# Gated feed-forward up stages split twice: 49 quarter products per gate and up tile, running sums in PSUM, part of the weight sums on GpSimd

## The chip, the cores and the metric

One Trainium2 chip, one of its eight cores. The metric is the device time of one execution in microseconds (us), all in fp32. Everything is one launch; weights and inputs come from the chip's memory (HBM).

## What is computed

Three blocks with a feed-forward network run one after the other on 512 tokens of width 1024. The first two have a gated network (w_ffn_gate, w_ffn_up of 1024 x 2816), the third a network with a short convolution. What the change touches is the gated one:

```python
f = rmsnorm(h, ln_ffn_pre[layer])                       # 512 x 1024
f = (silu(f @ w_ffn_gate[layer]) * (f @ w_ffn_up[layer])) @ w_ffn_down[layer]
h = h + rmsnorm(f, ln_ffn_post[layer])                  # layer = 0, 1
```

## The kernel before

The kernel is a list of phases. Each engine has its own instruction stream, written out by hand; semaphores order the streams. Weights come through a ring of four slots of 1 MB, filled by SyncE (SP): a slot's next load waits until TensorE has begun the last product that reads the slot (`half_done`).

`ffn_up` computes the two up products of one block in 11 **units**. A unit takes 256 columns of the first matrix (its tile t = 0, the gate) and 256 of the second (t = 1, the up tile); the hidden activations lie as (column, token). Each tile's product, 256 columns x 1024 x 512 tokens, is done by Strassen's scheme in Winograd's form: columns, contraction and tokens are halved, and 7 products (numbered p = 1 to 7) of sums of quarters take the place of 8. One product is 4 matmuls of a 128 x 128 weight block with 256 tokens. So a unit has 14 products or 56 matmuls, each product in a PSUM bank of its own, in the order `full_order` (p = 1, 2, 6, 5, 7, 4, 3, gate and up in turn).

What stands around them:

- VectorE (DVE) makes the sums of weight quarters for the next unit (`weight_sums`, L1732 to L1737, and `last_sums`, L1746: 8 instructions of 128x512), and adds the products up (`add`, L1760: 14 instructions of 128x256, one operand in PSUM). ScalarE (ACT) copies product 1 out of PSUM (L1687) and applies Silu (L1696). DVE multiplies gate and up halves (L1767).
- The down stage, `ffn_down`, uses the same scheme and needs sums of quarters of the hidden activations as its moving operand. `hidden_sums` makes them for each unit (`token_sums`, L1580 to L1583: 4 instructions of 128x256).
- In eight of the units, ACT squares a chunk (L261) and DVE adds it (L275) for another norm (`aside`).
- GpSimd (Pool) has nothing to do in these stages. It works in the residual updates (L432) and in the loop of the second block (L3237, L3246). In that loop its later steps wait (L3250) for DVE's products (L3150), though they read nothing that these write.

`ffn_down` has 28 products of 11 matmuls in four groups; its first two products begin before the last unit's hidden values are there (L1868), the rest is L1897. A group's weight sums are 4 instructions of 128x1408 on DVE (L1913 to L1920).

Of the kernel before, what the change touches and what calls it, by code (L numbers as in the profile page):

```python
# [1591 lines left out]

def ffn_up(k, name, nth, w1, w2, c1, c2, lead, conv=None, aside=None):
# [18 lines left out]
    def nth_of(order, u, *what):  # L1612
        return (nth * UNITS + u) * len(order) + order.index(what) + 1

    product = lambda u, p, t: nth_of(UP_ORDER, u, p, t)
    summed = lambda u, i, t: nth_of(UP_SUMS, u, i, t)
    copied = lambda u, t: 2 * (nth * UNITS + u) + t + 1
    added = lambda u, c, t: 2 * (len(ADDS) * (nth * UNITS + u) + ADDS.index(c)) + t + 1
# [210 lines left out]
def ffn_down(k, name, nth, w, post, up, aside=None):  # L1829
# [26 lines left out]

    def sync(k, sp):
        for g in range(G):
            for h, b in ((0, 0), (1, 0), (1, 1), (0, 1)):
                c = 256 * g + P * b  # L1860
                k.sp_stream.load(w[:, h, :, c:c + P], UNITS, P)

    def tensor(k, pe):
# [8 lines left out]
        for t, (p, what) in enumerate(early):  # L1872
            pe.wait_ge(k.up["added"], 2 * (len(ADDS) * ((nth + 1) * UNITS - 1) + ADDS.index("c22")) + t + 1)
# [1697 lines left out]
```

## Time and profile before

| | |
|---|---|
| time, median of 3 runs | 2575.21 us (2575.02 to 2578.98) |
| the profiled execution, its span | 2573.8 us |
| TensorE (PE) busy / weight loads (PEld) | 2460.1 us (96%) / 1922.6 us |
| DVE / ACT / Pool busy | 1364.2 / 519.6 / 127.6 us |
| the three up stages (1232 matmul records each) | 268.2, 269.2, 268.8 us |
| the three down stages | 133.7, 133.7, 134.0 us |

The span is read from the first to the last instruction of the profiled execution; it stands 1.4 us under the median of the runs. An fp32 matmul leaves two records in the trace, so a unit of 56 matmuls has 112, and 11 units have 1232. A line of a group of instructions has their count, then their busy time in us and the mean length of one in ns, then how long the engine stood idle before them and for whom.

### The profile page before, as it was taken

How to read it: one execution, taken by the hardware profiler on the slowest of the kernel's cores; microseconds unless marked ns; L12 is line 12 of the kernel's file. 1: busy time of each engine (PE TensorE's matmuls, PEld its weight loads, DVE VectorE, ACT ScalarE, POOL GpSimd, SP SyncE). 2: the span in 40 equal slices, each digit the busy share in tenths (PEclk: the TensorE clock that was granted, in tenths of full speed). 3: DMA queues.
4: the chain of work that ended last, by engine and by line, in shares of the span. 5: the costliest groups of instructions: out<-in, count | busy, mean ns of one | idle time of the engine just before them, and what ended most of it. 6: DMA issues, size and time to landing. Idle time of an engine off the chain costs nothing.

```text
span 2573.8 us, 45719 instructions
## 1 busy us (share of the span) xinstructions
PE 2460.1 (96%) x19672; PEld 1922.6 (75%) x19672; DVE 1364.2 (53%) x2613; ACT 519.6 (20%) x1046; POOL 127.6 (5%) x106
## 2 busy tenths in 40 slices
PE   8999999999999999999998999998889898999998
PEld 5945888888686548888885664557888746888887
DVE  5636555533454426555435465566666436787633
ACT  2121010000003421010001034224444223112101
POOL 0000000000000000000000000002222200000000
PEclk9999999999999999999999989999999998999999
DMA  5323332233222023232234210400000033223132
GB/s 171 123 84 129 99 98 67 78 90 111 67 66 67 1 66 119 78 98 81 75 90 145 74 33 2 120 1 3 4 4 4 4 112 117 67 98 99 52 84 78
DMA packets 222176, 190.31 MB, mean 74 GB/s; under 512 B 8711, under 2 KB 220072, under 8 KB 221976
## 3 DMA queue, kind: packets, MB, share of 16 engines
q1 hardware_dynamic: 221682, 187.29, 23.6%
q8 instruction: 157, 2.57, 0.4%
q14 instruction: 43, 0.35, 0.0%
q10 hardware_dynamic: 294, 0.09, 0.0%
HBM read 185.25 MB, written 2.10 MB: 73 GB/s over the span
## 4 chain that ended last, share of the span: by engine, by line
PE 90%; DVE 5%; issue 2%; ACT 1%; SPq 1%; POOL 1%; DMA 0%; POOLq 0%; DVEq 0%; ACTq 0%
PE psum L1676 31%; PE psum L1897 14%; PE psum L517 7%; PE psum L2780 6%; PE psum L1353 5%; PE psum L1349 4%; PE psum L1136 4%; PE psum L3335 2%; PE psum L1072 1%; PE psum L2787 1%; PE psum L2331 1%; PE psum L2349 1%; PE psum L539 1%; POOL sbuf L432 1%; PE psum L1115 1%
## 5 line engine op out<-in xcount | busy, mean ns | idle before, releaser
L1676 PE MATMUL psum<-sbuf 128*128 128x256 f32 x3696 | 806.0, 381 | 3.5 <-DVE sbuf L481 1.9
L1676 PEld LDWEIGHTS psum<-sbuf 128*128 128x128 f32 x3696 | 707.1, 191 | 102.1 <-issue 3.1
L1897 PE MATMUL psum<-sbuf 128*128 128x256 f32 x1716 | 370.9, 379 | 0.0
L1897 PEld LDWEIGHTS psum<-sbuf 128*128 128x128 f32 x1716 | 326.0, 190 | 44.3
L1760 DVE TENSOR_TENSOR sbuf<-sbuf,psum 128x256 f32<-128x256 f32 x462 | 177.6, 416 | 202.0 <-PE psum L1676 200.8
L2780 PE MATMUL psum<-sbuf 64*64 64x64 f32 (+1 forms) x5952 | 209.0, 223 | 29.9 <-DVE sbuf L3172 10.2
L2780 PEld LDWEIGHTS psum<-sbuf 64*64 64x64 f32 x5952 | 194.4, 136 | 43.5 <-issue 23.4
L517 PE MATMUL psum<-sbuf 128*128 128x512 f32 (+3 forms) x560 | 205.5, 524 | 0.3 <-issue 0.3
L517 PEld LDWEIGHTS psum<-sbuf 128*128 128x128 f32 (+2 forms) x560 | 104.5, 188 | 93.0 <-issue 87.0
L1933 DVE TENSOR_TENSOR sbuf<-sbuf,psum 128x256 f32<-128x256 f32 x84 | 34.0, 418 | 216.5 <-PE psum L1897 216.1
L432 POOL TENSOR_TENSOR sbuf<-sbuf 128x512 f32<-128x512 f32 x30 | 37.8, 1280 | 1885.9 <-DVE sbuf L418 1885.7
L1353 PE MATMUL psum<-sbuf 128*128 128x256 f32 (+2 forms) x536 | 122.3, 389 | 0.0
L1353 PEld LDWEIGHTS psum<-sbuf 128*128 128x128 f32 x536 | 99.1, 190 | 23.5 <-issue 3.2
L1349 PEld LDWEIGHTS psum<-sbuf 128*128 128x128 f32 x1008 | 113.8, 192 | 2.8 <-issue 2.4
L1136 PE MATMUL psum<-sbuf 128*128 128x512 f32 x256 | 114.3, 595 | 0.6 <-DVEq L622 0.6
L1349 PE MATMUL psum<-sbuf 128*128 128x128 f32 x1008 | 113.8, 275 | 0.0
L1696 ACT ACTIVATE sbuf<-sbuf 128x512 f32<-128x512 f32 x44 | 27.7, 630 | 399.9 <-DVE sbuf L1760 399.9
L3237 POOL TENSOR_TENSOR sbuf<-sbuf 128x512 f32<-128x512 f32 x60 | 75.0, 1274 | 547.4 <-DVE sbuf L3161 517.0
L1411 DVE TENSOR_TENSOR sbuf<-sbuf,psum 128x256 f32<-128x256 f32 (+1 forms) x119 | 53.4, 450 | 70.9 <-PE psum L1353 39.5
L1746 DVE TENSOR_TENSOR sbuf<-sbuf 128x512 f32<-128x512 f32 x66 | 44.4, 689 | 81.2 <-PE psum L1676 67.2
L1136 PEld LDWEIGHTS psum<-sbuf 128*128 128x128 f32 x256 | 46.8, 190 | 51.9 <-issue 51.2
L3172 DVE TENSOR_TENSOR sbuf<-sbuf,psum 128x256 f32<-128x256 f32 x120 | 47.5, 402 | 64.0 <-PE psum L2780 63.8
(281 smaller groups left out, 2653.7 us busy)
## 6 DMA issues: line engine op xcount, KB each, us to landing
sbuf<-in_w_mod_dram SPq DMA_DIRECT2D x24, 1024.0 KB, 5.1
sbuf<-in_w_ffn_gate_dram SPq DMA_DIRECT2D x22, 1024.0 KB, 5.5
sbuf<-in_w_ffn_up_dram SPq DMA_DIRECT2D x22, 1024.0 KB, 7.8
sbuf<-in_w_ffn_down_dram SPq DMA_DIRECT2D x32, 704.0 KB, 5.9
sbuf<-in_w_up_dram SPq DMA_DIRECT2D x22, 1024.0 KB, 7.4
sbuf<-in_w_out_dram SPq DMA_DIRECT2D x12, 1024.0 KB, 6.7
sbuf<-in_w_in_dram SPq DMA_DIRECT2D x12, 1024.0 KB, 5.6
sbuf<-in_w_down_dram SPq DMA_DIRECT2D x16, 704.0 KB, 6.4
```

What stands on the lines that cost most here:

```text
L432: pool.tensor_tensor(k.H[:, c, :], k.H[:, c, :], j.tmp[:, n % 3, :], ALU.add).then_inc(j.moved, 1)
L517: mm = pe.matmul(bank, w[:, q, c0:c0 + m], rhs(k0 + q), start=start and q == 0, stop=stop and q == kc - 1)
L1136: mm = pe.matmul(bank_of(b), tiles[b // 2][:, q, (b % 2) * P:(b % 2) * P + P], MIX[:, q, :], start=q == 0, stop=q == KD - 1)
L1349: mm = pe.matmul(self.bank(p)[:, t * P:(t + 1) * P], x[:, q, :], w[:, q, :], start=q == 0, stop=q == 3)
L1353: mm = pe.matmul(self.bank(p)[:, c0:c1], w[:, q, :], x[:, q, :], start=q == 0, stop=q == 3)
L1411: dve.tensor_tensor(out, base, flat(self.bank(p)), ALU.add).then_inc(self.added, 1)
L1676: mm = pe.matmul(bank, w[:, q, :], rhs[:, q, :], start=q == 0, stop=q == 3)
L1760: dve.tensor_tensor(out, base, bank_of(u, p, t), ALU.add).then_inc(s["added"], 1)
L1897: mm = pe.matmul(bank_of(g, p), wt[:, q, :], rhs_of[p][:, q, :], start=q == 0, stop=q == UNITS - 1)
L2780: mm = pe.matmul(out[h], lhsT[h], rhs[h], start=start, stop=stop)
L3237: pool.tensor_tensor(split(LOFF[lv]), split(GB[g % 2][:, :, 0, :]), both_level(lv), ALU.mult).then_inc(sems["loff"], 1)
L3335: mm = pe.matmul(block_bank(b), tiles[b // 2][:, q, (b % 2) * P:(b % 2 + 1) * P], MIX[:, q, :], start=q == order(b)[0], stop=q == order(b) ...
```

## The change

`ffn_up_quarters` takes the place of `ffn_up` in the two gated blocks; the third keeps `ffn_up`. Unit 0 of each stage stays as it was. In the other ten units the gate and up tile together are one product of 512 columns x 1024 x 512 tokens. It is halved twice: the outer scheme makes 7 products m of halves (m = 1, 2, 4 and 7 read a half of a tile as it is or after a difference, 5 and 6 read `S1`, `S2`), and each of those is 7 inner products p of quarters: 128 columns x 256 x 128 tokens, 2 matmuls each. So a unit has 49 quarter products, 98 matmuls of a 128 x 128 block with 128 tokens.

- The 7 inner products of one m lie side by side in a pair of PSUM banks as 7 x 128 = 896 columns. Where the outer scheme adds one m to another (6, 7 and 4 onto 1; `PAIR_A`), TensorE accumulates into the same columns, and ACT copies the running sum out after 1, 6, 7 and 4 (128x896). DVE adds 2, 5, 5 and 3 to those copies (`take`, 128x896, one operand in PSUM) and then does the inner scheme's additions for two of the four outer results at once (`combine`, 5 instructions, twice per unit).
- The weight sums: GpSimd makes `S1`, `S2`, `A11 - A21` and `A12 - S2` (128x1024 each) and the inner sums of m = 5 and m = 4 (128x256, 4 each); DVE makes the inner sums of m = 1 and 2 together, of 3 and 7 together (128x512, 4 each) and of 6 (128x256, 4).
- The inner sums of the moving operand are made once, in unit 0 (`turn_moving`, 12 instructions of 128x512 on DVE; `turn_last`, 4 of 128x256 on GpSimd).
- The sums of the hidden activations need room that the new buffers take. DVE now makes one difference per unit (`hidden_difference`, in all three up stages), and `ffn_down` makes two of the other three at its start (`first_sums`: 7 instructions of 128x1408 where 4 were), with its first group's products in another order.

```diff
+QUART_ORDER = (1, 2, 6, 5, 7, 3, 4)
+PARTS = (1, 2, 4, 5, 6, 7, 3)
...
+        for g in range(1, UNITS):
+            for m in QUART_ORDER:
+                wait_pair(g, m)
...
+                wait_halves(g, m)
+                out = 1024 * pair_of(g, m)
+                for p in PARTS:
+                    if p == 5:
+                        wait_sums(g, m)
+                    at = out + P * PLACE[p]
+                    for q in range(2):
+                        mm = pe.matmul(k.psum[:, at:at + P], weights(g, m, p, q), moving(m, p, q), start=q == 0 and p in (1, 2) and m in (1, 2, 5, 3),
+                                       stop=q == 1, skip_group_check=True)
...
+        def weight_sums(g, n):
+            m, then = ((1, 2), (6, None), (3, 7))[n]
...
+            dve.tensor_tensor(T(1), x(P), x(512 + P), ALU.add).then_inc(s["sum"], 1)
+            dve.tensor_tensor(T(3), x(0), x(P), ALU.subtract).then_inc(s["sum"], 1)
+            dve.wait_ge(s["sum"], done + 1)
+            dve.tensor_tensor(T(2), T(1), x(0), ALU.subtract).then_inc(s["sum"], 1)
+            dve.wait_ge(s["sum"], done + 3)
+            dve.tensor_tensor(T(4), x(512), T(2), ALU.subtract).then_inc(s["sum"], 1)
...
+            wait_product(dve, g, m)
+            dve.tensor_tensor(hold(g, to), hold(g, to), pair(pair_of(g, m)), ALU.add).then_inc(s["added"], 1)
...
+        for g in range(1, UNITS):
+            if g >= 2:
+                weight_sums(g, 1)
+                combine(g - 1, ("c12", "c21"), added(g - 1, "c12"))
+            take(g, "c11")
+            weight_sums(g, 2)
+            if g >= 2:
+                gated_products(g - 1)
+            take(g, "v2")
+            take(g, "c22")
+            combine(g, ("c11", "c22"), added(g, "c22"))
+            if g + 1 < UNITS:
+                weight_sums(g + 1, 0)
+            take(g, "c12")
...
+        for g in range(1, UNITS):
...
+            pool.tensor_tensor(S1, A21, A22, ALU.add).then_inc(s["pooled"], 1)
+            pool.wait_ge(s["pooled"], pooled(g, 1))
+            pool.tensor_tensor(S2, S1, A11, ALU.subtract).then_inc(s["pooled"], 1)
+            pool.tensor_tensor(A21, A11, A21, ALU.subtract).then_inc(s["pooled"], 1)
+            if g >= 2:
+                wait_product(pool, g - 1, 4)
+            own_sums(g, 5, 3)
...
+            wait_product(pool, g, 2)
+            pool.wait_ge(s["pooled"], pooled(g, 2))
+            pool.tensor_tensor(A12, A12, S2, ALU.subtract).then_inc(s["pooled"], 1)
+            wait_product(pool, g, 5)
+            own_sums(g, 4, 8)
...
-    order = [(0, 1)]
-    for g in range(G):
+    order = [(0, 1), (0, 2), (0, 7), (0, 3), (0, 6), (0, 4), (0, 5), (1, 1)]
+    for g in range(1, G):
...
-        ph.append(ffn_up(k, f"ffn_up{L}", L, k.a["w_ffn_gate"][L], k.a["w_ffn_up"][L], 0, 0, lead, aside=aside))
+        ph.append(ffn_up_quarters(k, f"ffn_up{L}", L, k.a["w_ffn_gate"][L], k.a["w_ffn_up"][L], 0, 0, lead, aside=aside))
```

TensorE's stream at the first gated up stage (a row is a line, an operation, its output's shape and how many follow each other). Before, from the end of the norm to the rest of the down stage:

```order
L318 MATMUL psum<-sbuf 32x128 x32
L2143 MATMUL psum<-sbuf 128x2 x8
L325 MATMUL psum<-sbuf 128x128 x4
L1676 MATMUL psum<-sbuf 128x256 x616
L1868 MATMUL psum<-sbuf 128x256 x22
L285 MATMUL psum<-sbuf 128x256
L1897 MATMUL psum<-sbuf 128x256 x286
```

Now:

```order
L318 MATMUL psum<-sbuf 32x128 x32
L2600 MATMUL psum<-sbuf 128x2 x8
L325 MATMUL psum<-sbuf 128x128 x4
L1945 MATMUL psum<-sbuf 128x256 x56
L2008 MATMUL psum<-sbuf 128x128 x980
L2307 MATMUL psum<-sbuf 128x256 x22
L285 MATMUL psum<-sbuf 128x256
L2338 MATMUL psum<-sbuf 128x256 x286
```

616 matmuls of 256 tokens became 56 of 256 (unit 0) and 980 of 128 (ten units of 98).

GpSimd's stream, with the semaphores that a row waits for. Before, its first rows; nothing of its stands between the residual updates (L432):

```order
L658 UNCONDITIONAL_BRANCH [waits barrier_Pool_Activation_PE_DVE_SP_gather]
L432 ISA [waits phase_end_scalar,phase_end_vector,phase_end_tensor]
L432 TENSOR_TENSOR sbuf<-sbuf 128x512 [waits phase_end_scalar,post_scaled,phase_end_vector,phase_end_tensor]
L432 TENSOR_TENSOR sbuf<-sbuf 128x512 [waits post_scaled] x4
L432 TENSOR_TENSOR sbuf<-sbuf 128x512 [waits phase_end_scalar,phase_end_vector,phase_end_tensor,post_scaled]
L432 TENSOR_TENSOR sbuf<-sbuf 128x512 [waits post_scaled] x4
```

Now, one of the ten units (the second; the others read the same):

```order
L2247 TENSOR_TENSOR sbuf<-sbuf 128x1024 [waits up_product,tile_landed2,tile_landed1]
L2249 TENSOR_TENSOR sbuf<-sbuf 128x1024 [waits up_pooled]
L2250 TENSOR_TENSOR sbuf<-sbuf 128x1024
L2217 TENSOR_TENSOR sbuf<-sbuf 128x256 [waits half_done]
L2218 TENSOR_TENSOR sbuf<-sbuf 128x256
L2220 TENSOR_TENSOR sbuf<-sbuf 128x256 [waits up_pooled]
L2222 TENSOR_TENSOR sbuf<-sbuf 128x256 [waits up_pooled]
L2258 TENSOR_TENSOR sbuf<-sbuf 128x1024 [waits up_pooled,up_product]
L2217 TENSOR_TENSOR sbuf<-sbuf 128x256 [waits up_product]
L2218 TENSOR_TENSOR sbuf<-sbuf 128x256
L2220 TENSOR_TENSOR sbuf<-sbuf 128x256 [waits up_pooled]
L2222 TENSOR_TENSOR sbuf<-sbuf 128x256 [waits up_pooled]
```

12 instructions per unit, 6144 elements per partition in all, both operands in SBUF.

DVE's stream in the middle of a unit. Before, from product 2 to the next unit's sums:

```order
L1746 TENSOR_TENSOR sbuf<-sbuf 128x4x128 [waits up_sum,up_product] x2
L1760 TENSOR_TENSOR sbuf<-sbuf,psum 128x256 [waits up_product,up_copied] x2
L1582 TENSOR_TENSOR sbuf<-sbuf 128x256
L1582 TENSOR_TENSOR sbuf<-sbuf 128x256 [waits dve_steps]
L1583 TENSOR_TENSOR sbuf<-sbuf 128x256 [waits dve_steps]
L1583 TENSOR_TENSOR sbuf<-sbuf 128x256
L1760 TENSOR_TENSOR sbuf<-sbuf,psum 128x256 [waits up_product,up_copied] x2
L1760 TENSOR_TENSOR sbuf<-sbuf,psum 128x256 [waits up_product,up_added] x2
L1732 TENSOR_TENSOR sbuf<-sbuf 128x512 [waits up_product,tile_landed3]
```

Now, from `gated_products` of the unit before to the next unit's sums of m = 1 and 2 (a row of 128x2x2x128 or 128x2x256 is 512 elements, one of 128x2x128 is 256):

```order
L2162 TENSOR_TENSOR sbuf<-sbuf 128x1024 [waits up_gated,up_added]
L1596 TENSOR_TENSOR sbuf<-sbuf 128x256 [waits dve_steps]
L2132 TENSOR_TENSOR sbuf<-sbuf,psum 128x896 [waits up_product,up_copied] x2
L2150 TENSOR_TENSOR sbuf<-sbuf 128x2x128 [waits up_added]
L2151 TENSOR_TENSOR sbuf<-sbuf 128x2x128
L2153 TENSOR_TENSOR sbuf<-sbuf 128x2x2x128 [waits up_added]
L2155 TENSOR_TENSOR sbuf<-sbuf 128x2x256 [waits up_added]
L2156 TENSOR_TENSOR sbuf<-sbuf 128x2x128
L2118 TENSOR_TENSOR sbuf<-sbuf 128x2x256 [waits up_product,tile_landed3]
L2119 TENSOR_TENSOR sbuf<-sbuf 128x2x256
L2121 TENSOR_TENSOR sbuf<-sbuf 128x2x256 [waits up_sum]
L2123 TENSOR_TENSOR sbuf<-sbuf 128x2x256 [waits up_sum]
```

Of the 14 adds with an operand in PSUM, 4 wider ones are left; the additions that they carried stand as instructions with both operands in SBUF. Counted over a whole unit, DVE has 24 such instructions now: 11 of 256 elements, 12 of 512, 1 of 1024.

## Rows read from the trace of the kernel before

**Rows 1.** The page: span, and busy time of each engine.
```profile
span 2573.8 us, 45719 instructions
PE 2460.1 (96%) x19672; PEld 1922.6 (75%) x19672; DVE 1364.2 (53%) x2613; ACT 519.6 (20%) x1046; POOL 127.6 (5%) x106
```
**Rows 2.** Busy time by stage: up and down, layer 0, then layer 1, then block two's up.
```profile
core 0: us, PE busy (x) PEld busy (x) DVE busy (x) ACT busy (x) POOL busy (x), PEclk, DMA share, GB/s
232.20:500.40 268.20, 268.12 (x1232) 235.16 (x1232) 154.16 (x326) 26.01 (x53) 0.00 (x0) 0.99 0.27 85
500.60:634.30 133.70, 133.66 (x622) 117.45 (x626) 47.48 (x65) 7.20 (x13) 0.00 (x0) 1.00 0.38 106
973.80:1243.00 269.20, 269.16 (x1232) 236.11 (x1232) 154.15 (x325) 26.03 (x53) 0.00 (x0) 0.99 0.26 83
...
2152.30:2421.10 268.80, 268.69 (x1232) 235.82 (x1232) 206.37 (x396) 59.62 (x93) 0.00 (x0) 0.99 0.25 82
```
**Rows 3.** Groups of instructions in the first up stage, 232.2 to 500.4 us, by shape.
```profile
L1676 PE MATMUL psum<-sbuf 128*128 128x256 f32 x1232 | 268.1, 381 | 0.9 <-DVE sbuf L481 0.9
...
L1760 DVE TENSOR_TENSOR sbuf<-sbuf,psum 128x256 f32<-128x256 f32 x153 | 59.0, 416 | 70.1 <-PE psum L1676 70.1
L1735 DVE TENSOR_TENSOR sbuf<-sbuf 128x512 f32<-128x512 f32 x22 | 15.2, 692 | 0.7
...
L1582 DVE TENSOR_TENSOR sbuf<-sbuf 128x256 f32<-128x256 f32 x20 | 8.4, 421 | 0.3
```
**Rows 4.** Groups over the whole span: matmuls of 128 tokens, 128x128 weights.
```profile
L1349 PE MATMUL psum<-sbuf 128*128 128x128 f32 x1008 | 113.8, 275 | 0.0
```
**Rows 5.** Groups over the whole span, DVE: other sizes.
```profile
L1582 DVE TENSOR_TENSOR sbuf<-sbuf 128x1024 f32<-128x1024 f32 x6 | 7.3, 1221 | 0.8 <-POOLq L622 0.4 <-ACTq L622 0.4
L3161 DVE TENSOR_TENSOR sbuf<-psum,sbuf 128x512 f32<-128x512 f32 x20 | 13.6, 681 | 4.5 <-PE psum L2780 3.5 <-PE psum L2787 0.8
L2762 DVE TENSOR_TENSOR sbuf<-sbuf 128x768 f32<-128x768 f32 x4 | 3.8, 958 | 0.1
L1915 DVE TENSOR_TENSOR sbuf<-sbuf 128x1408 f32<-128x1408 f32 x12 | 19.5, 1625 | 0.4
```
**Rows 6.** Groups over the whole span, GpSimd.
```profile
L3237 POOL TENSOR_TENSOR sbuf<-sbuf 128x512 f32<-128x512 f32 x60 | 75.0, 1274 | 547.4 <-DVE sbuf L3161 517.0 <-DVE sbuf L3150 30.4
L432 POOL TENSOR_TENSOR sbuf<-sbuf 128x512 f32<-128x512 f32 x30 | 37.8, 1280 | 1885.9 <-DVE sbuf L418 1885.7
```
**Rows 7.** Timeline of DVE in a unit: start us, us, instructions in a row.
```profile
420.60 1.28 DVE L1737 TENSOR_TENSOR sbuf<-sbuf 128x512 f32<-128x512 f32 x2
421.80 1.73 DVE L1760 TENSOR_TENSOR sbuf<-sbuf,psum 128x256 f32<-128x256 f32 x5
```
**Rows 8.** Timeline of a residual update: GpSimd beside DVE, one SBUF operand.
```profile
219.78 6.34 POOL L432 TENSOR_TENSOR sbuf<-sbuf 128x512 f32<-128x512 f32 x5 [219.34 <-DVE sbuf L418]
220.18 0.74 DVE L418 SCALAR_TENSOR_TENSOR sbuf<-sbuf,psum 128x512 f32<-128x512 f32 x1
220.84 0.68 DVE L426 TENSOR_TENSOR sbuf<-sbuf,psum 128x512 f32<-128x512 f32 x1
```
**Rows 9.** The second block's loop, 1756.6 to 2031.2 us: busy time, and two of DVE's groups.
```profile
1756.60:2031.20 274.60, 242.13 (x7946) 228.20 (x7945) 175.52 (x379) 110.13 (x236) 89.62 (x72) 0.98 0.02 4
...
L3144 DVE TENSOR_TENSOR sbuf<-sbuf 128x512 f32<-128x512 f32 x10 | 6.9, 692 | 10.7 <-ACT sbuf L3065 10.7
L3150 DVE TENSOR_TENSOR sbuf<-sbuf 128x512 f32<-128x512 f32 x10 | 6.9, 691 | 0.3
```
**Rows 10.** Timeline of that loop: the last product before a GpSimd burst, and the burst.
```profile
1827.34 0.69 DVE L3150 TENSOR_TENSOR sbuf<-sbuf 128x512 f32<-128x512 f32 x1
...
1828.11 3.73 POOL L3237 TENSOR_TENSOR sbuf<-sbuf 128x512 f32<-128x512 f32 x3 [5.44 <-DVE sbuf L3150]
```
**Rows 11.** Timeline at the start of the first down stage.
```profile
500.64 9.73 PE L1868 MATMUL psum<-sbuf 128*128 128x256 f32 x44 [0.26 <-issue]
...
506.82 1.62 DVE L1913 TENSOR_TENSOR sbuf<-sbuf 128x1408 f32<-128x1408 f32 x1 [2.87 <-DMA sbuf<-in_w_ffn_down_dram]
```

More of the change, by code:

```diff
@@ L1572 @@
 LAST_READ = {2: "c11", 6: "u2", 5: "c22", 7: "u3", 4: "c21", 3: "c12"}
-UP_SIGNALS = ("product", "sum", "act_sum", "copied", "added", "centred", "tapped", "gated", "hidden")
-DOWN_ORDER = (1, 2, 4, 6, 5, 7, 3)
+UP_SIGNALS = ("product", "sum", "act_sum", "copied", "added", "centred", "tapped", "gated", "hidden", "pooled")
 DOWN_SIGNALS = ("product", "sum", "copied", "added")
@@ L1610, in ffn_up @@
     bank_of = lambda u, p, t: k.bank[running(u, p, t) % 8][:, 0:N2]
[L1612 to L1618, printed above, removed]
-    conv_unit = lambda u, n: 4 * u + n
-    gated = lambda u, n: 2 * (UNITS * nth + u) + n
+    product = lambda u, p, t: base["product"] + len(UP_ORDER) * u + UP_ORDER.index((p, t)) + 1
+    summed = lambda u, i, t: base["sum"] + len(UP_SUMS) * u + UP_SUMS.index((i, t)) + 1
+    copied = lambda u, t: base["copied"] + 2 * u + t + 1
+    added = lambda u, c, t: base["added"] + 2 * (len(ADDS) * u + ADDS.index(c)) + t + 1
+    conv_unit = lambda u, n: 4 * u + n
+    gated = lambda u, n: base["gated"] + 2 * u + n
+    for what, n in (("product", len(UP_ORDER)), ("sum", len(UP_SUMS)), ("copied", 2), ("added", 2 * len(ADDS)), ("gated", 2)):
+        k.up_count[what] += n * UNITS
+    k.up_count["act_sum"] += 4
+    k.up_clear = [added(UNITS - 1, "c22", t) for t in range(2)]
     def tile(u, t):
@@ L1821, in vector @@
                 norm_add_one_vector(k, dve, aside, u - 1)
-        hidden_sums(UNITS - 1)
+        hidden_difference(k, dve, UNITS - 1)
     ph = Phase(name, sync=sync, tensor=tensor, vector=vector, scalar=conv_scalar if conv else scalar)
+    ph.soft = True
+    return ph
+QUART_ORDER = (1, 2, 6, 5, 7, 3, 4)
+PARTS = (1, 2, 4, 5, 6, 7, 3)
+PLACE = {7: 0, 4: 1, 5: 2, 1: 3, 2: 4, 6: 5, 3: 6}
+SPAN = len(PLACE) * P
+PAIR_A, PAIR_B, PAIR_C = (0, 3), 1, 2
+QUART_COPIES = ("one", "u2", "u3", "c21")
@@ L1833, in ffn_down @@
     k.plan += 16
-    M, s, G = k.M, k.down, KD // 2
+    M, s, G, up_clear = k.M, k.down, KD // 2, k.up_clear
     Y = view(M, A_Y, KD, S)
@@ L1858, in sync @@
         for g in range(G):
-            for h, b in ((0, 0), (1, 0), (1, 1), (0, 1)):
-                c = 256 * g + P * b
+            for what in tiles(g):
+                h, c = int(what[1]) - 1, 256 * g + P * (int(what[0]) - 1)
                 k.sp_stream.load(w[:, h, :, c:c + P], UNITS, P)
@@ L1872, in tensor @@
         for t, (p, what) in enumerate(early):
[L1873 removed]
+            pe.wait_ge(k.up["added"], up_clear[t])
             wait_tile(pe, 0, what)
@@ L1891, in tensor @@
                 wait_tile(pe, g, {1: "11", 2: "12", 4: "22"}[p])
-            else:
+            if g == 0:
+                pe.wait_ge(s["sum"], summed(0, {7: 1, 3: 4, 6: 5, 4: 6, 5: 7}[p]))
+            elif p in (6, 5, 7, 3):
                 pe.wait_ge(s["sum"], summed(g, {6: 2, 5: 4, 7: 4, 3: 4}[p]))
```

397 lines of the change are left out of this document (375 added, 22 removed).

## The prediction

> **What bounds the kernel now.** I read the stages first [rows 2]. In both gated up stages TensorE is busy all the time (268.12 of 268.20 us, 269.16 of 269.20 us), at a granted clock of 0.99 of 2.4 GHz; DVE is busy for 154 us of it, ACT for 26, GpSimd for none. The groups say the same [rows 3]: PE stood idle 0.9 us before the stage's 1232 records, while the adds on DVE waited 70.1 us for PE. So a unit is as long as its records: 268.1 / 11 = 24.37 us, 112 records of 0.2176 us. Nothing that shortens DVE's work there can gain, and work added to DVE is free up to some 10 us per unit. The two stages are 537 us of a span of 2573.8 us [rows 1]. All sums are made against that span, which stands 1.4 us under the median.
>
> **What TensorE gains.** Ten units of each stage go from 56 matmuls of 256 tokens to 98 of 128. The nearest rows are the 1008 records of 128 tokens with 128x128 weights [rows 4]: 113.8 / 1008 = 0.1129 us each, back to back. A unit is then 98 x 2 x 0.1129 = 22.13 us, 2.24 us less than 24.37; twenty units give 44.8 us. That is all there is to gain: the unit keeps 7/8 of its columns, and a little of it is lost since the short record costs more than half of the long one (0.1129 against 0.1088).
>
> **What the side engines must now do in 22.1 us.**
> GpSimd has 12 instructions per unit, 6144 elements, or 512 on average. The trace has 128x512 alone: 1.274 and 1.280 us [rows 6], five in a row in 6.34 us [rows 8]. If the length is a straight line in the size, whatever its fixed part, 12 instructions of 512 elements on average take 12 x 1.27 = 15.3 us.
> DVE has 24 instructions with both operands in SBUF: 11 of 256 at 0.421 us, 12 of 512 at 0.692 [rows 3], one of 1024 at 1.221 [rows 5]: 4.6 + 8.3 + 1.2 = 14.1 us by their lengths. Where they follow each other without a wait they start closer together (two of 512 in 1.28 us, so 0.60 apart; five of 256 in 1.73 us, so 0.34 [rows 7]): 3.7 + 7.2 + 1.1 = 12.1 us by their starts. Eight of ten units have one more of 256 for the side norm. The four `take`s have one operand in PSUM: 256 elements take 0.416 us [rows 3], 512 take 0.681 [rows 5], so 896 by the same line 1.08 us, 4.3 us per unit.
> Each engine alone fits: PE 22.1, DVE 16.5 to 18.8, GpSimd 15.3 us. So the question is whether DVE and GpSimd can work at the same time.
>
> **What the two cost each other.** Beside DVE instructions with one SBUF operand, nothing: during five GpSimd additions in a row DVE's took 0.74 and 0.68 us [rows 8], the same as elsewhere. Beside an instruction with two SBUF operands the trace has no row at all. In the loop of block two GpSimd is busy for 89.6 of 274.6 us, and the two product groups shown for 13.8 us; by chance they would have met for 13.8 x 89.6 / 274.6 = 4.5 us, and they never do [rows 9]. Five of GpSimd's bursts start just behind such a product, as the one at 1828.11, 0.08 us after the product's end at 1828.03 [rows 10]. The program's own wait (L3250) brings that about, so it is a hint that the two are kept apart, not a price. The price has two ends. At the lower one they don't touch: 0 us. At the upper one they take turns, each instruction shutting the other engine out: then a unit is at least GpSimd's 15.3 us plus DVE's 12.1 to 14.5 us (the side norm's 0.4 with it), 27.4 to 29.8 us, more than PE's 22.1 and more than the 24.37 of before.
> The residual update [rows 8] has the other kind of operand; the loop has the right kind and shows only separation. I take the end with turns, and of it the middle, 28.6 us per unit: the `take`s (4.3 us) can lie beside GpSimd and add nothing, and PE idles 6.5 us. Against 24.37 that is +4.2 us, over twenty units +85 us.
>
> The Trainium skill speaks against this change on that point. Its page "SBUF — State Buffer", section "Who interferes with whom", says that a VectorE instruction with two SBUF inputs contends with a GpSimd instruction that reads SBUF, since its second input comes through a read interface that they share, and that the one that comes second is held until the first is done. By that rule the sum is the one with turns; without it, the one without. No run here shows it yet.
>
> **The rest, at about nothing.**
> - Unit 0 keeps its 56 matmuls and gets 12 instructions of 512 more on DVE for the moving operand (12 x 0.60 = 7.2 us) and 4 short ones on GpSimd. DVE is busy some 14 us of that unit's 24.4 [rows 2], so PE covers them; without that cover up to 2 us per stage.
> - Three of four hidden sums leave DVE in all three up stages (3 x 0.42 us per unit). In the third stage PE is busy 268.69 of 268.80 us [rows 2], so nothing comes of it.
> - The down stage's first sums grow from 4 to 7 instructions of 1.62 us [rows 5], +4.9 us on DVE. PE has 44 records (9.73 us) of products 1 and 2 ahead [rows 11], while the weights are there 6.2 us after their start (506.82 against 500.64); then products 7 and 3 need the first and fourth of the seven. Each product takes 22 x 0.2176 = 4.8 us against 1.62 us for a sum, so each is ready in time, the first one barely. Without that cover 0 to 2 us per down stage. Behind them on DVE stand the side norm and the group's adds, which PE needs only seven banks later (some 33 us).
> - After the last unit come a copy, five additions, Silu, the product and the difference, some 7 us. PE has twenty chunks of the two early products to do, 20 x 2 x 0.2176 = 8.7 us, before it needs the last hidden values.
>
> **How it could go otherwise.**
> 1. *They don't touch (faster).* Nothing slows down in [rows 8], and DVE and GpSimd both fit into 22.1 us. Then PE sets the unit: 2573.8 - 44.8 + 1.4 = 2530 us, 2525 to 2545 with the waits named above. It holds if a stretch of the new stage shows DVE's 0.69 us instructions beside GpSimd's.
> 2. *They share in part (near the old time).* If DVE's two-operand instructions only stretch, say by half, while GpSimd is busy (15.3 of 22.1 us, 69%): 14.1 x 0.5 x 0.69 = 4.9 us more, DVE at 18.8 + 4.9 = 23.7 us becomes the bound, and with its own waits for products a unit is 23.7 to 25.5 us: -13 to +23 us, 2562 to 2598. It turns slower from the point where DVE passes 24.37 us.
> 3. *DVE's waits alone.* DVE has 22.1 - 18.8 = 3.3 us of slack; a `take` waits for its product, and the weight sums queued behind it are what PE waits for next. If these waits come to more than the slack, a unit is 23 to 24.4 us, the time 2548 to 2575. Before, the adds waited for 70.1 us over 11 units [rows 3] and PE lost nothing, since sums were made almost a unit ahead; now those of m = 3 and 7 are made inside the unit.
>
> **How the numbers follow.** Forecast, they take turns: 2573.8 + 85 + 1.4 = 2660 us; its own range is 27.4 to 29.8 us per unit, +61 to +109, with what the covers may cost up to 2690: 2635 to 2690. Chance 0.56, by the loop's hint [rows 10] against the undisturbed update [rows 8]. Rival 1 has 0.27, rival 2 0.12, rival 3 0.05. Both signs hold much of the chance, so the range reaches from the free case to the dear end of turns: 2525 to 2690. 0.2% is 5 us, about what a measurement of this kernel can tell from none. Faster: all of rival 1, a third of rival 2 and most of rival 3, 0.35; the same 0.05; slower 0.60.
>
> **What would show it.** In the gated up stages: L2008's records at 0.113 us and 22.1 us of PE per unit say the first step is right. With turns, PE's busy time falls to three quarters of the stage, its idle time ends on GpSimd and DVE sums (L2222, L2123), the stages last about 310 us, and DVE's or GpSimd's instructions are longer than their rows here or stand idle without a wait of the program. Without turns the stages last some 246 us with PE busy throughout. The forecast is wrong if 512-element instructions of DVE lie beside GpSimd's at 0.69 and 1.27 us.

## The result, and the profile after

The changed kernel takes 2700.2 us (median of 4 runs, 2696.4 to 2704.2) against 2575.1 us: ratio 1.048, 95% interval 1.047 to 1.049. It is slower, as forecast, and 10 us beyond the dear end of the range. The profiled execution spans 2702.3 us, 128.5 us more than the one of [rows 1].

Busy time by stage, to be held against [rows 2]: unit 0 of the first gated stage with the gap behind it, the ten quarter units of either stage, the first down stage.

```profile
core 0: us, PE busy (x) PEld busy (x) DVE busy (x) ACT busy (x) POOL busy (x), PEclk, DMA share, GB/s
237.00:266.90 29.90, 26.54 (x112) 22.73 (x112) 29.55 (x44) 2.05 (x3) 13.13 (x8) 0.93 0.26 83
266.90:566.60 299.70, 245.15 (x1960) 242.80 (x1960) 233.37 (x291) 49.70 (x67) 161.49 (x116) 0.90 0.21 67
1069.20:1368.70 299.50, 244.99 (x1960) 242.64 (x1960) 233.25 (x291) 49.72 (x67) 161.52 (x116) 0.90 0.21 67
566.80:700.40 133.60, 133.59 (x622) 117.36 (x624) 57.52 (x68) 9.00 (x16) 0.00 (x0) 1.00 0.36 103
```

A quarter unit lasts 29.96 us, and TensorE works 24.5 of them. In the kernel before, the ten units behind unit 0 took 241.6 / 10 = 24.16 us each, and 24.26 us in the second stage (rows further down). So the twenty units cost 58.1 + 56.9 = 115 us of the 128.5. The gap of 3.3 us behind unit 0, once per stage, costs 6.6 us. Another 4.9 us stand ahead of the first up stage: it begins at 237.1 instead of 232.3, but in the runs below it begins anywhere from 231.6 to 236.8, so the change is not shown to be the cause. The last 2 us are spread over the rest.

The groups of the first stage's quarter units (266.9 to 566.6 us) say who waits, and which instructions are longer than their rows in [rows 3] (0.42 us for 256 elements, 0.69 for 512):

```profile
L2008 PE MATMUL psum<-sbuf 128*128 128x128 f32 x1960 | 245.2, 292 | 57.7 <-DVE sbuf L2123 53.2 <-DVE sbuf L2083 4.6
L2132 DVE TENSOR_TENSOR sbuf<-sbuf,psum 128x896 f32<-128x896 f32 x40 | 43.3, 1083 | 50.8 <-ACT sbuf L2030 28.2 <-PE psum L2008 22.6
L2153 DVE TENSOR_TENSOR sbuf<-sbuf 128x512 f32<-128x512 f32 x19 | 29.4, 1548 | 0.7
L2151 DVE TENSOR_TENSOR sbuf<-sbuf 128x256 f32<-128x256 f32 x19 | 25.1, 1323 | 0.0
L2250 POOL TENSOR_TENSOR sbuf<-sbuf 128x1024 f32<-128x1024 f32 x9 | 22.6, 2510 | 0.0
L2217 POOL TENSOR_TENSOR sbuf<-sbuf 128x256 f32<-128x256 f32 x19 | 20.0, 1054 | 41.4 <-PE psum L2008 41.4
```

PE waits for DVE's weight sums (L2123) once per unit. The takes (L2132), with an operand in PSUM, are undisturbed: 1.08 us each, here as in e1 below. The combination's 256-element instruction (L2151) takes 1.32 us on average. The timeline of one unit shows what happens to it:

```profile
407.90 1.09 DVE L2132 TENSOR_TENSOR sbuf<-sbuf,psum 128x896 f32<-128x896 f32 x1 [2.74 <-ACT sbuf L2030]
409.02 0.51 DVE L2150 TENSOR_TENSOR sbuf<-sbuf 128x256 f32<-128x256 f32 x1
409.33 2.42 POOL L2249 TENSOR_TENSOR sbuf<-sbuf 128x1024 f32<-128x1024 f32 x1
409.45 2.57 DVE L2151 TENSOR_TENSOR sbuf<-sbuf 128x256 f32<-128x256 f32 x1
411.70 2.53 POOL L2250 TENSOR_TENSOR sbuf<-sbuf 128x1024 f32<-128x1024 f32 x1
412.06 2.73 DVE L2153 TENSOR_TENSOR sbuf<-sbuf 128x512 f32<-128x512 f32 x1
414.19 1.17 POOL L2217 TENSOR_TENSOR sbuf<-sbuf 128x256 f32<-128x256 f32 x1
414.82 1.09 DVE L2155 TENSOR_TENSOR sbuf<-sbuf 128x512 f32<-128x512 f32 x1
...
419.67 0.69 DVE L2123 TENSOR_TENSOR sbuf<-sbuf 128x512 f32<-128x512 f32 x1
420.28 1.08 DVE L2132 TENSOR_TENSOR sbuf<-sbuf,psum 128x896 f32<-128x896 f32 x1
420.42 0.79 PE L2008 MATMUL psum<-sbuf 128*128 128x128 f32 x2 [5.97 <-DVE sbuf L2123]
```

L2151 is issued while L2249 runs and ends just behind it (412.02 against 411.75); then L2250 goes, and L2153 ends behind that. Records lie beside each other because a held instruction's record runs while it waits. Nine instructions, L2150 to L2123, take 11.3 us here (409.02 to 420.36). PE, which needs the last of them, stands idle for 5.97 us.

The second cost is in the clock. Stretches of the unit before that one, from PE's idle time on:

```profile
383.90:389.80 5.90, 0.00 (x0) 0.00 (x0) 5.83 (x8) 0.92 (x1) 3.92 (x4) 0.86 0.60 196
389.80:392.80 3.00, 2.97 (x14) 2.97 (x15) 2.97 (x7) 0.00 (x0) 0.00 (x0) 0.50 0.00 0
392.80:395.80 3.00, 3.00 (x19) 3.00 (x19) 2.16 (x5) 1.65 (x3) 0.00 (x0) 0.63 0.00 0
395.80:398.80 3.00, 3.00 (x29) 3.00 (x29) 1.09 (x1) 0.72 (x2) 1.25 (x1) 1.00 0.03 5
```

After the idle time PE runs at the lower of its two levels (0.50, 1.2 of 2.4 GHz): 14 and 19 records in 3 us, then 29 again. That is most of what makes 196 records take 24.5 us instead of the 21.9 of e1 below.

### The profile page after: what moved, and what is told of

It is laid out like the page before. It is cut to its first block, busy times and chain, and to the rows that moved or that the text cites. A ratio compares the mean times of both kernels' runs of the same rounds, so it can differ in the third digit from the quotient of the medians.

```text
span 2702.3 us, 49191 instructions
## 1 busy us (share of the span) xinstructions
PE 2469.5 (91%) x21352; PEld 1983.5 (73%) x21352; DVE 1598.3 (59%) x2605; ACT 574.7 (21%) x1086; POOL 476.9 (18%) x354
## 4 chain that ended last, share of the span: by engine, by line
PE 78%; DVE 15%; issue 3%; ACT 2%; SPq 1%; POOL 1%; DMA 0%; POOLq 0%; DVEq 0%; ACTq 0%
PE psum L2338 14%; PE psum L2008 12%; PE psum L1683 10%; PE psum L517 7%; PE psum L3237 6%; PE psum L1354 4%; PE psum L1350 4%; PE psum L1137 4%; PE psum L3792 2%; DVE sbuf L2153 2%; DVE sbuf L2151 2%; PE psum L1073 1%; PE psum L539 1%; PE psum L3244 1%; DVE sbuf L2119 1%
## 5 line engine op out<-in xcount | busy, mean ns | idle before, releaser
L2008 PE MATMUL psum<-sbuf 128*128 128x128 f32 x3920 | 490.2, 292 | 115.6 <-DVE sbuf L2123 106.4
L2008 PEld LDWEIGHTS psum<-sbuf 128*128 128x128 f32 x3920 | 485.5, 208 | 120.7 <-DVE sbuf L2123 110.2
L2338 PE MATMUL psum<-sbuf 128*128 128x256 f32 x1716 | 371.0, 379 | 0.8 <-DVE sbuf L2366 0.8
L2338 PEld LDWEIGHTS psum<-sbuf 128*128 128x128 f32 x1716 | 325.9, 190 | 45.5 <-issue 1.1
L432 POOL TENSOR_TENSOR sbuf<-sbuf 128x512 f32<-128x512 f32 x30 | 37.8, 1278 | 1352.9 <-DVE sbuf L418 1352.6
L1683 PE MATMUL psum<-sbuf 128*128 128x256 f32 x1232 | 267.7, 380 | 1.7 <-ACT sbuf L493 1.7
L1683 PEld LDWEIGHTS psum<-sbuf 128*128 128x128 f32 x1232 | 235.1, 191 | 34.0 <-issue 1.9
L2030 ACT ACTIVATE sbuf<-psum 128x896 f32<-128x896 f32 x80 | 73.3, 917 | 481.0 <-PE psum L2008 313.8
L2132 DVE TENSOR_TENSOR sbuf<-sbuf,psum 128x896 f32<-128x896 f32 x80 | 86.7, 1083 | 101.5 <-ACT sbuf L2030 56.5
L2390 DVE TENSOR_TENSOR sbuf<-sbuf,psum 128x256 f32<-128x256 f32 x84 | 33.5, 418 | 189.6 <-PE psum L2338 189.2
L1354 PEld LDWEIGHTS psum<-sbuf 128*128 128x128 f32 x536 | 99.1, 190 | 23.5 <-issue 3.2
L1350 PEld LDWEIGHTS psum<-sbuf 128*128 128x128 f32 x1008 | 113.8, 192 | 2.8 <-issue 2.4
L1350 PE MATMUL psum<-sbuf 128*128 128x128 f32 x1008 | 113.8, 275 | 0.0
L1767 DVE TENSOR_TENSOR sbuf<-sbuf,psum 128x256 f32<-128x256 f32 x154 | 59.2, 416 | 68.9 <-PE psum L1683 68.9
```

The lines of the kernel that those rows point to most:

```text
L1350: mm = pe.matmul(self.bank(p)[:, t * P:(t + 1) * P], x[:, q, :], w[:, q, :], start=q == 0, stop=q == 3)
L1354: mm = pe.matmul(self.bank(p)[:, c0:c1], w[:, q, :], x[:, q, :], start=q == 0, stop=q == 3)
L1683: mm = pe.matmul(bank, w[:, q, :], rhs[:, q, :], start=q == 0, stop=q == 3)
L1767: dve.tensor_tensor(out, base, bank_of(u, p, t), ALU.add).then_inc(s["added"], 1)
L2008: mm = pe.matmul(k.psum[:, at:at + P], weights(g, m, p, q), moving(m, p, q), start=q == 0 and p in (1, 2) and m in (1, 2, 5, 3), stop=q == ...
L2030: act.activation(hold(g, to), pair(pair_of(g, m)), ACT.Copy).then_inc(s["copied"], 1)
```

## The experiments

The theory: GpSimd and DVE's two-operand instructions shut each other out; TensorE pays in idle time, and again in clock. Each kernel but e13 is the changed kernel with the edit shown (its main lines); times of before are from the same chip.

### GpSimd's work taken away, and its reading (e1, e2)

e1 (S1, S2 and the inner sums alike), then e2 (all twelve alike):

```diff
-            A11, A12, A21, A22 = (M[:, halves(g, m):halves(g, m) + 1024] for m in (1, 2, 7, 4))
+            A11, A12, A21, A22 = (M[:, halves(g, m):halves(g, m) + 8] for m in (1, 2, 7, 4))
```

```diff
-            pool.tensor_tensor(S1, A21, A22, ALU.add).then_inc(s["pooled"], 1)
+            pool.memset(S1, 1.0).then_inc(s["pooled"], 1)
```

> GpSimd's instructions of the gated stages keep their number, order and waits, but work on 8 elements per partition instead of 256 or 1024; the rest of their sums is left out of the computation. Theory (GpSimd and DVE's two-operand instructions take turns, and TensorE pays for it twice: about 6 us idle per unit, and a lower clock behind the idle time): the idle time goes, the clock with it, the ten quarter units last 245 to 252 us instead of 299.6, the records of L2008 go from 0.125 back to 0.113 us, and the time is about 2535 us (2525 to 2550). Rival 1 (DVE's own work and waits are too long by themselves): the stage stays near 290 to 300 us and the time at 2680 to 2700. Rival 2 (the short records are slow in themselves at 0.125 us, clock or no clock): no idle time, but 24.5 us per unit, about 2585 us.

> GpSimd writes the same tiles at the same places, but reads nothing: each addition or subtraction is a memset of the same size, so all of GpSimd's sums are left out of the computation. If it is GpSimd's reading that shuts DVE out: DVE's instructions beside it keep 0.42 and 0.69 us, and the time is as without GpSimd's work, 2530 to 2550 us. If GpSimd's mere presence or its writing does it: DVE's instructions are still stretched to the length of the memset beside them, and the time stays between 2600 and 2700 us.

Measured: e1 2535.8 us, e2 2533.1 us, before 2577.8 (ratios 0.983 and 0.982). The ten quarter units of e1's first stage and their PE group (the second stage, 219.2 us, reads the same):

```profile
263.00:482.30 219.30, 219.23 (x1962) 219.01 (x1960) 173.85 (x288) 49.73 (x67) 26.66 (x115) 1.00 0.31 96
L2008 PE MATMUL psum<-sbuf 128*128 128x128 f32 x1960 | 219.2, 275 | 0.0
```

PE never waits, the clock stays at 1.00, a record is 0.1118 us and a unit 21.9 us. Both rivals fall: DVE's own work and waits fit, and the short records are not slow in themselves. In e2's timeline DVE's additions stand beside memsets as if these were not there, here one in unit 0, then the first and the last of the same nine instructions:

```profile
248.75 0.95 POOL L2247 MEMSET sbuf<- 128x1024 f32 x1 [22.33 <-PE psum L1945]
249.10 0.68 DVE L2096 TENSOR_TENSOR sbuf<-sbuf 128x512 f32<-128x512 f32 x1
...
320.45 0.42 DVE L2150 TENSOR_TENSOR sbuf<-sbuf 128x256 f32<-128x256 f32 x1
...
324.59 0.31 POOL L2217 MEMSET sbuf<- 128x256 f32 x1 [5.39 <-PE psum L2008]
324.84 0.69 DVE L2123 TENSOR_TENSOR sbuf<-sbuf 128x512 f32<-128x512 f32 x1
```

The nine take 5.1 us (320.45 to 325.53) against 11.3: the 6.2 us that they are held in the changed kernel come close to PE's idle 5.97 us. A memset is shorter than an addition (0.31 us for 256 elements and 0.95 for 1024, against 0.72 and 2.36), so e2 by itself shows only that DVE is not held while one runs.

### DVE's side (e5, e7)

All of `weight_sums`, `combine` and the product alike; first e5, then e7 (`single` adds an axis of length 1):

```diff
-            dve.tensor_tensor(T(1), x(P), x(512 + P), ALU.add).then_inc(s["sum"], 1)
+            dve.tensor_copy(T(1), x(P)).then_inc(s["sum"], 1)
```

```diff
-            dve.tensor_tensor(T(1), x(P), x(512 + P), ALU.add).then_inc(s["sum"], 1)
+            dve.tensor_reduce(T(1), single(x(P)), AX_X, ALU.add).then_inc(s["sum"], 1)
```

> The other side: GpSimd is as in the changed kernel, but DVE's weight sums, combinations and products in the quarter units read one operand instead of two (copies of the same shapes), so these additions are left out of the computation. If two operands on DVE's side are needed for the conflict: no copy is longer than about 0.7 us, GpSimd's 1024-element instructions all take about 2.35 us and its 256-element ones 0.72 us, and the time is 2530 to 2550 us. If any DVE instruction that reads SBUF conflicts: copies of 2 us and more stand beside GpSimd's, and the time stays above 2600 us.

> As e5, but DVE's weight sums, combinations and products in the quarter units are reductions over an axis of length 1: still one operand in SBUF (the additions are left out of the computation), but at the ordinary rate, where e5's copies ran at twice the rate (512 elements in 0.43 us against 0.69) and were held for up to 2.46 us. If the conflict comes from DVE's second read path, which two operands need and a double-rate copy uses too: the reductions take about 0.42 us for 256 elements and 0.69 for 512 wherever they stand, GpSimd's instructions 2.36 and 0.73 us, and the time is that without GpSimd's work, 2533 to 2545 us. If every DVE instruction that reads SBUF conflicts: reductions of 2 us and more beside GpSimd's, and 2640 us or more.

Measured: e5 2649.2 us (1.027), e7 2545.3 us (0.988). Two lines of e5's timeline, then four of e7's at the same place:

```profile
392.99 2.41 POOL L2249 TENSOR_TENSOR sbuf<-sbuf 128x1024 f32<-128x1024 f32 x1
393.11 2.44 DVE L2151 COPY sbuf<-sbuf 128x256 f32<-128x256 f32 x1
```

```profile
387.71 2.37 POOL L2253 TENSOR_TENSOR sbuf<-sbuf 128x1024 f32<-128x1024 f32 x1
387.80 0.41 DVE L2155 TENSOR_REDUCE sbuf<-sbuf 128x256 f32<-128x256 f32 x1
388.25 0.69 DVE L2157 TENSOR_REDUCE sbuf<-sbuf 128x512 f32<-128x512 f32 x1
388.97 0.69 DVE L2159 TENSOR_REDUCE sbuf<-sbuf 128x512 f32<-128x512 f32 x1
```

My first reading, that two operands are needed, missed: a copy has one and is held for 2.44 us. But it runs at twice the rate: 256 elements more add some 0.15 us to a copy (0.29 to 0.44 us, where it is hardly held), against 0.27 us to an addition (0.42 to 0.69). The reductions, one operand at the ordinary rate, are never held, and with GpSimd's whole work beside them the ten quarter units take 220.5 us, close to e1's 219.3. What e7's time has above e1's stands mostly in and behind unit 0, which keeps its two-operand sums. So DVE is held where it reads two SBUF operands, or one at the double rate. That a second read path of DVE is behind both is argued from these cases; no run shows the path itself. The Trainium skill, page "SBUF — State Buffer", section "Who interferes with whom", has the same three cases (copies in their two-port modes and two-input instructions contend, `tensor_reduce` on trn2 never); the runs agree with all three.

### The clock by itself (e4)

```diff
+                if m == 1 and g >= 2:
+                    for _ in range(24):
+                        pe.matmul(k.psum[:, out + P * PLACE[1]:out + P * PLACE[1] + P], weights(g, 1, 1, 0), moving(1, 1, 0), start=True, stop=True,
+                                  skip_group_check=True)
                 for p in PARTS:
```

> Nothing is left out; TensorE gets useless work on top: 24 matmuls of 128 tokens per unit (48 records, 5.4 us at 0.113 us) ahead of m = 1 in units 2 to 10, into columns that the next matmul overwrites, so that it computes where it would wait for the weight sums (about 6 us). Theory (the clock falls because of the idle time, and the records are longer for that alone): the granted clock of the quarter units rises from 0.90 to 0.97 or more, the unit loses some 2 us although TensorE has more to do, 27.5 to 28.5 us, and the time is 2655 us (2640 to 2675). Rival (the records are slow in themselves, or the clock has another cause): the records stay at 0.125 us, the time at 2695 to 2720 us.

Measured: 2672.5 us (1.036; before 2577.8), 28 us less than the changed kernel with more work for PE. Its quarter units, the first stage:

```profile
263.40:544.30 280.90, 271.80 (x2392) 269.63 (x2392) 233.65 (x291) 49.62 (x67) 161.80 (x116) 0.99 0.23 71
L2012 PE MATMUL psum<-sbuf 128*128 128x128 f32 x1960 | 225.0, 277 | 12.2 <-DVE sbuf L2127 7.7 <-DVE sbuf L2087 4.5
```

A unit takes 28.1 us at a clock of 0.99, its own records 0.1148 us. The conflict is all still there (DVE and GpSimd are busy for 233.7 and 161.8 us, as in the changed kernel); some 1.9 us of each unit (29.96 - 28.1) were the clock.

### The conflict where nobody waits (e13)

The kernel before, with GpSimd made busy:

```diff
...
+        for u in range(1, UNITS):
+            pool.wait_ge(s["product"], product(u, 1, 0))
+            for n in range(12):
+                size = wide if n % 3 == 0 else short
+                pool.wait_ge(s["idle"], 120 * nth + 12 * (u - 1) + n)
+                pool.tensor_tensor(size(mem["CT"]), size(mem["TA"]), size(mem["TA"] + 1024), ALU.add).then_inc(s["idle"], 1)
```

> The kernel before, nothing left out; GpSimd gets twelve useless additions in units 1 to 10 of both gated stages (four of 1024 and eight of 256 elements, 6144 per unit as in the changed kernel), into a buffer that nobody reads there, and nobody waits for them. Theory (the conflict lengthens DVE's instructions, but costs time only where TensorE waits for the held ones): DVE's 512-element sums are stretched to 2.5 us and more beside the 1024-element additions, DVE's busy time in the stages grows from 154 to 200 us and more, and the time stays within 15 us of before (2570 to 2590 us), since these sums are made almost a unit ahead. Rival (the conflict itself slows the unit, whoever waits): 2610 us and more.

Measured: 2576.9 us, ratio 1.0005 (0.9993 to 1.0018). First stage, busy time and two groups:

```profile
232.00:500.00 268.00, 267.07 (x1228) 234.69 (x1228) 238.65 (x326) 25.46 (x52) 169.01 (x120) 0.99 0.28 88
L1732 DVE TENSOR_TENSOR sbuf<-sbuf 128x512 f32<-128x512 f32 x22 | 34.5, 1570 | 0.0
L275 DVE TENSOR_TENSOR sbuf<-sbuf 128x256 f32<-128x256 f32 x7 | 17.3, 2470 | 0.2
```

DVE's busy time grows from 154.2 to 238.7 us, the side norm's add from 0.42 to 2.47 us, and PE loses nothing: the sums are made almost a unit ahead. The conflict costs only through what waits for the held instructions.

### The work on one engine, or elsewhere (e3, e10)

e3, DVE's loop (all twelve sums stand in it, GpSimd has none); then e10, GpSimd's (TensorE's waits for these sums follow their new order):

```diff
             take(g, "v2")
+            own_sums(g, 4, 8)
             take(g, "c22")
+            if g + 1 < UNITS:
+                outer_sums(g + 1)
             combine(g, ("c11", "c22"), added(g, "c22"))
```

```diff
+                pool.wait_ge(s["sum"], summed(g, 4))
             pool.tensor_tensor(S1, A21, A22, ALU.add).then_inc(s["pooled"], 1)
             pool.wait_ge(s["pooled"], pooled(g, 1))
             pool.tensor_tensor(S2, S1, A11, ALU.subtract).then_inc(s["pooled"], 1)
+            if g >= 2:
+                pool.wait_ge(s["sum"], summed(g, 8))
+                wait_product(pool, g - 1, 4)
+            own_sums(g, 5, 2)
             pool.tensor_tensor(A21, A11, A21, ALU.subtract).then_inc(s["pooled"], 1)
-            if g >= 2:
-                wait_product(pool, g - 1, 4)
-            own_sums(g, 5, 3)
...
```

> Nothing is left out: DVE makes GpSimd's twelve sums per unit too, GpSimd has nothing to do in the gated stages. DVE then has 12.1 us of its own two-operand work by starts, 4.3 us of takes, 0.4 for the side norm and 4 x 1.15 + 8 x 0.34 = 7.3 us more, 24.1 us per unit, and no conflict. Theory (the conflict is the cost): shorter than the changed kernel although one engine does the work of two: 24.1 to 27 us per unit, with some more in unit 0: 2585 to 2650 us. Rival (DVE's work and waits are the cost): longer than the changed kernel, over 2700 us.

> Nothing is left out: the same instructions, only GpSimd's burst stands elsewhere: S1 and S2 wait until DVE has made the next unit's sums for m = 1 and 2, the rest until DVE has made those for m = 6, and A11 - A21 follows the sums for m = 5. If the place of the burst is what costs (it holds the sums that TensorE needs next): the wait at m = 1 goes, others come later in the unit, since the two engines still have to share; in turns the two need about 24.5 us per unit (12 of GpSimd's at 2.04 and 0.53 us beside DVE's at 0.60 and 0.34): 25 to 28 us per unit, 2600 to 2660 us. If only the amount of work counts and its place does not: 29 to 30 us per unit, 2680 to 2700 us, with TensorE's idle time at another place.

Measured: e3 2627.0 us (1.020), e10 2708.5 us (1.051). In e3 one engine does the work of two, 73 us faster: 26.6 us per unit, DVE busy for 24.6 of them. e10 missed: 31.2 us per unit, over both of its ranges. Its PE timeline shows one long wait of 5.25 us per unit as before, now inside m = 7:

```profile
372.63 21.24 PE L2008 MATMUL psum<-sbuf 128*128 128x128 f32 x168 [5.25 <-DVE sbuf L2123]
```

The sums for m = 3 and 7 need A12 - S2, now the last of a chain in which GpSimd waits for DVE (101.6 us for L2123 from 290 to 540 us) and DVE for GpSimd (28.6 us for L2260). So e10 doesn't tell place from amount; that stays open.

### What DVE allows (e9, e11, e14)

GpSimd keeps S1 alone, behind DVE's `own_sums(g, 4, 8)`; the rest stands in DVE's loop. Its middle in e11, and what e14 changed:

```diff
             own_sums(g, 4, 8)
             take(g, "v2")
             take(g, "c22")
-            take(g, "c12")
+            combine(g, ("c11", "c22"), added(g, "c22"))
             if g + 1 < UNITS:
                 weight_sums(g + 1, 0)
-            combine(g, ("c11", "c22"), added(g, "c12"))
+            take(g, "c12")
```

> Nothing is left out: from unit 2 on GpSimd makes only S1, placed beside two takes of DVE (which read PSUM), and DVE makes the other eleven sums, in another order (take c12 ahead of the combination, the weight sums of the next unit ahead of both). DVE has 24.1 - 1.2 = 22.9 us per unit, TensorE 21.9. Theory: no conflict is left but a little of S1, so 23 to 24 us per unit and 2555 to 2590 us, some 3.5 us per stage of it still in unit 0, where GpSimd works as in the changed kernel. If S1 is held or holds as before, or DVE's waits for products add up: 25 us and more per unit, over 2600 us.

> Nothing is left out: e9 with two changes. The take v2 stands behind DVE's own sums for m = 4, next to the takes c22 and c12, so that GpSimd's S1 (2.36 us) has three takes (3.2 us) beside it and DVE no longer stands idle 1.76 us per unit for product 3; and in unit 0 DVE makes all sums for unit 1 (as in e3), since GpSimd's burst there cost 3.9 us more than e3's unit 0 (31.2 against 27.3 us). Theory (DVE alone is the bound in e9, 25.1 us per unit of which 1.76 idle): 23.4 to 23.8 us per unit, 2605 - 20 x 1.5 - 2 x 3.5 = 2568 us (2555 to 2582), level with the kernel before or a little faster. If S1 collides with something else or PE's lower clock stays: 2585 us and more.

> Nothing is left out: e11 with DVE's first combination back ahead of the next unit's weight sums and the take c12 behind them. In e11 DVE still stood idle 1.9 us per unit at c12 for product 3; now the combination (2.5 us) fills that time, and only its first instruction meets the end of S1 (0.5 us). Theory (DVE's own work, 23.2 us per unit, is the bound once it waits for nothing): 23.4 to 23.8 us per unit instead of 25.1, TensorE's idle time about 1 us per unit instead of 2.3, 2598 - 20 x 1.5 = 2568 us (2558 to 2580), just ahead of the kernel before. If the idle time only moves to another take: 2590 us and more.

Measured: 2605.0 (1.011), 2598.2 (1.009) and 2587.8 us (1.0037, 1.0025 to 1.0049). S1 runs beside two takes without touching them, here in e11:

```profile
353.71 2.08 DVE L2132 TENSOR_TENSOR sbuf<-sbuf,psum 128x896 f32<-128x896 f32 x2
353.93 2.37 POOL L2286 TENSOR_TENSOR sbuf<-sbuf 128x1024 f32<-128x1024 f32 x1 [22.16 <-DVE sbuf L2175]
357.70 1.09 DVE L2132 TENSOR_TENSOR sbuf<-sbuf,psum 128x896 f32<-128x896 f32 x1 [1.91 <-PE psum L2008]
```

All three took longer than their theories' ranges. e11 gained only what unit 0 gave (PE goes from it into unit 1 without a gap): its ten quarter units take 25.3 us each, e9's 25.1. The wait of 1.91 us for product 3 in the last line above is not in every unit. Of the seven in e11 from 290 to 480 us, two have it; in the other five it is 0.28 us:

```profile
331.54 1.09 DVE L2132 TENSOR_TENSOR sbuf<-sbuf,psum 128x896 f32<-128x896 f32 x1 [0.28 <-PE psum L2008]
```

The two are those in which PE's clock fell. PE waits 2.22 us once in each unit; the first 3 us behind that wait, in the unit of this line and in the one of 357.70 us:

```profile
326.26:329.26 3.00, 3.00 (x26) 3.00 (x27) 2.93 (x7) 0.85 (x1) 0.00 (x0) 1.00 0.00 0
350.79:353.79 3.00, 3.00 (x19) 3.00 (x20) 2.93 (x7) 0.33 (x1) 0.00 (x0) 0.72 0.03 5
```

Such a unit lasts 26.15 us, the others 24.52: at the lower clock product 3 is late, and DVE waits for it. With the hidden difference on GpSimd as well (e12, expected 2562 us) it was 2598.4 us. In e14 PE waits twice per unit, 0.85 and 1.34 us, and its clock stays up:

```profile
290.00:480.00 190.00, 174.60 (x1531) 171.75 (x1530) 185.74 (x311) 39.90 (x55) 17.00 (x8) 1.00 0.28 88
```

A unit is 24.6 us with DVE busy for 98% of it, no shorter than the units of e11 whose clock did not fall. So e14's gain goes with the clock; whether the shorter waits keep it up is not shown. What is left is DVE's own work, some 24.2 us (24.52 - 0.28), where I had taken 23.2 us from e9's starts. That is as long as the 24.16 us of before. No version here beats the kernel before; the best is 112 us faster than the changed one.

## Why the prediction missed: the turns were right, the unit's sum was not

- **What bounds before, and what TensorE gains.** Right: e1 has 21.9 us per unit, 0.1118 us per record (0.1129 taken), and without the conflict 2535.8 us where rival 1 had 2530.
- **They take turns.** Right, by e1, e2, e5 and e7; the rule cited in the prediction held. Rival 1's condition (nothing touches) fell with the timeline of the result, rival 3 (DVE's own waits) with e1. Rival 2 (a stretch in part) doesn't fit a 0.42 us instruction that takes 2.57.
- **The failed step: the unit as GpSimd's time plus DVE's, with PE's 22.13 us kept in it although PE idles 6.5 us.** The runs show a unit of PE's records plus PE's wait. e4 leaves both engines' work as it is, and the unit falls to 28.1 us; GpSimd stands idle for 13.8 us of a unit (299.7 - 161.5 over ten), so the sum of the two does not bind. The term that left the range is PE's: behind the idle time the clock falls, and PE's part is 24.5 us: +2.4 us, over twenty units +48 us (e4's records, at a clock of 0.99, take 22.5 us per unit). The trace of before had the warning. In [rows 2] it is hidden in the mean of 0.99; cut finer, unit 0, right behind a norm in which PE waits, stands at 0.93 and the rest of the stage at 1.00, and the first 3 us of it at 0.50:

```profile
232.20:258.80 26.60, 26.54 (x114) 22.84 (x115) 22.89 (x45) 3.29 (x5) 0.00 (x0) 0.93 0.27 83
258.80:500.40 241.60, 241.58 (x1120) 212.32 (x1118) 131.26 (x282) 22.72 (x48) 0.00 (x0) 1.00 0.27 85
1000.40:1243.00 242.60, 242.58 (x1124) 213.19 (x1123) 131.32 (x282) 23.04 (x49) 0.00 (x0) 1.00 0.27 85
232.20:235.20 3.00, 2.94 (x7) 2.43 (x8) 3.00 (x5) 0.00 (x0) 0.00 (x0) 0.50 1.10 349
```

  The "dear end of turns", 29.8 us, had no such term, so the range ended 10 us too low.
- **The idle time itself.** 6.5 us forecast, 5.45 measured, -21 us, and rightly placed (L2123). That the two are near is luck: the sum that gave it, all of GpSimd's work and all of DVE's one after the other, is not what binds. What counts is the one chain of nine instructions that PE waits for, held 6.2 us. In turns, a pair also costs less than the two lengths: in the unit above GpSimd's 256 elements begin at 414.19 and 415.32 us, DVE's 512 at 416.70 and 417.83, both 1.13 us apart, not 0.72 + 0.69.
- **The rest at nothing.** Right for the down stages (133.6 us), the third up stage and the tail. Wrong for unit 0: its `turn_moving` on DVE met GpSimd's first burst, and PE waited 3.3 us per stage (forecast up to 2), +7 us; in e1 PE goes on without a wait there. Its baseline, too: the units took 24.16 and 24.26 us before, not 24.37, +3 us. The gap in the changed kernel:

```profile
253.82 2.84 DVE L2096 TENSOR_TENSOR sbuf<-sbuf 128x512 f32<-128x512 f32 x1
266.95 3.39 PE L2008 MATMUL psum<-sbuf 128*128 128x128 f32 x28 [3.30 <-DVE sbuf L2083]
```

Together 2573.8 + 85 + 48 - 21 + 7 + 3 = 2696 us, and 4.9 us ahead of the first stage: 2701 of the 2702.3 us of the span.

## What to carry to other kernels

Before work goes to GpSimd, look at what DVE does at that time: instructions that read two operands from SBUF, and copies at double rate, take turns with it, those with an operand in PSUM don't (e11's takes), and only a held instruction that somebody waits for costs time (e13 against the changed kernel). When a forecast contains idle time on TensorE, price its records there at the lower clock too, from a row behind a known gap; behind a short wait take both prices as possible (e11). Before a wait is called the same in every unit, look at more than one. Useless matmuls in a wait that can't be removed can pay (e4: 28 us).

## What was not expected of the hardware

A copy with one operand conflicts with GpSimd, a reduction of the same size does not (2.44 against 0.41 us for 256 elements). And the clock behind a wait is not one price. With 5.97 us of idle time per unit a record takes 0.125 us on average, with 3.1 us (e3) 0.120, with 2.2 us (e9) 0.118, with none 0.112; but the means of e3 and e9 mix two kinds of unit. Behind the same 2.22 us in e9, 196 records take 22.5 us in some units and 23.9 in others, and in e11 their first 3 us stand at a clock of 1.00 or of 0.72. What decides between the two no run here shows. In e14 (waits of 0.85 and 1.3 us) a record takes 0.115 us at a clock of 1.00, so that much is not the clock; behind a wait, 3 us hold 26 records at a clock of 1.00 (e11), later 29.
